# Six groups of modulation columns: from a stage of their own to pieces beside the stages of another block

### What does this kernel compute?

```python
x = first_block(x, ...)           # below; does not use c
# second block:
cond = jax.nn.silu(c)                              # (1, 1024)
mod = cond @ w_ada[l] + b_ada[l]                   # w_ada: 1024 x 6144, 24 MB
sh1, sc1, gt1, sh2, sc2, gt2 = jnp.split(mod, 6, axis=-1)
h = rms_norm(x, g_pre_mix[l]) * (1.0 + sc1) + sh1
...
x = x + gt1 * rms_norm(mix, g_post_mix[l])

def first_block(x, ...):
    for i in range(2):
        x = x + 0.5 * swiglu(rmsnorm(x, ffn_norm[i, 0]), ...)
        h = rmsnorm(x, mix_norm[i])
        x = x + (chunked_sgu(h, ...) if i == 0 else pool_mixer(h, ...))
        x = x + 0.5 * swiglu(rmsnorm(x, ffn_norm[i, 1]), ...)
    return rmsnorm(x, final_norm)
```

### What does the change do?

The stage `adaptive_columns` is gone. A `Modulations` object holds its buffers from the start; each of six stages of the first block gets a part that it begins (loads and multiplies one sixth at the stage's end, in PSUM bank 7) and the next stage gets one that has begun (ScalarE copies the rows, TensorE turns them, VectorE writes the columns). A SwiGLU stage both turns one group and begins another; the spatial gate and the mixer turn one in their first projection and begin one in their last. Units are loaded into one new buffer and three places that are idle in the stage, so the ring is not used for them. The final norm turns the last group; the norms' sums move from bank 7 to bank 6.

```diff
 # dense_down
         def _(sp):
             weights.issue(sp)
+            if part is not None:
+                part.load(sp, range(4))
             if following is not None:
                 following.issue(sp)
 ...
+                if u == 1 and norm is not None and part is not None:
+                    part.turn(pe)
+            if part is not None:
+                part.multiply(pe)
 # feed_forward, sync engine
             ahead.issue(sp)
+            if part is not None:
+                part.load(sp, (0,))
+                sp.wait_ge(*K.low_written(2))
+                banks.ready(sp, first_up[1][0])
+                part.load(sp, (1,))
 ...
             for u, unit in enumerate(first_down + loop_down):
                 ring.vacant(sp, unit)
                 load_down(sp, u, unit)
+            if part is not None:
+                last_up = loop_up[1][1][1]
+                sp.wait_ge(banks.full[last_up[0]], last_up[2] + trips)
+                part.load(sp, (2, 3))
 # feed_forward, TensorE
             up_parts(0, up, up_bank, 3, 2)
+            if part is not None:
+                part.turn(pe)
             with pe.Fori(0, trips) as i:
 ...
             with pe.Fori(0, down_trips) as i:
                 for u, unit in enumerate(loop_down):
                     down(i, peeled + u, unit, u)
+            if part is not None:
+                part.multiply(pe)
 # feed_forward, ScalarE (dense_up and dense_down the same)
             norm.root(act)
+            if part is not None:
+                part.read_rows(act)
 # feed_forward, VectorE (dense_up and dense_down the same)
             norm.invert(dve)
+            if part is not None:
+                part.write_columns(dve)
             with dve.Fori(0, trips) as i:
 # dense_up, TensorE
                 m.then_inc(banks.full[at[0]], 1)
+                if j == 1 and part is not None:
+                    part.turn(pe)
 # transformer_blocks
-    swiglu(K, ahead[-1], w_out[1, 1], 3 * DT, prepare(lambda: AdaptiveWeights(K, a)))
-    rmsnorm(K, K.x[:, :, :], K.x, lambda t: K.param("final_norm", t), DT)
-    adaptive_columns(K, a, ahead[-1])
+        swiglu(K, ..., prepare(lambda: UpWeights(K, spatial_columns(a))), M.beside(None, 0))
+        spatial_gate(K, a, ..., M.beside(0, None), M.beside(None, 1))
+        swiglu(K, ..., M.beside(1, 2))
+        swiglu(K, ..., M.beside(2, 3))
+        pool_mixer(K, a, ..., M.beside(3, None), M.beside(None, 4))
+        swiglu(K, ahead[-1], w_out[1, 1], 3 * DT, part=M.beside(4, 5))
+        rmsnorm(K, K.x[:, :, :], K.x, lambda t: K.param("final_norm", t), DT, modulation=M.beside(5, None))
```

More of the change, by code:

```diff
@@ L284, in transpose_tokens, with rmsnorm @@
         last.then_inc(K.banks.full[b], 1)
-def rmsnorm(K, src, dst, gain, tiles, shift=None, add_to=None, loads=None):
+def rmsnorm(K, src, dst, gain, tiles, shift=None, add_to=None, loads=None, modulation=None):
     nc = K.nc
-    bank = K.banks.take(7)
+    bank = K.banks.take(6)
+    if modulation is not None:
+        modulation.plan_first()
     chunks = 4 if tiles == DT else 1
@@ L308, in _ @@
             K.banks.ready(act, bank)
-            nc.scalar.activation(rms[:, :], K.ps[7][:, 0:S], ACT.Sqrt, bias=K.col("eps"),
-                                 scale=1.0 / (tiles * P)).then_inc(K.banks.free[7], 1)
+            nc.scalar.activation(rms[:, :], K.ps[6][:, 0:S], ACT.Sqrt, bias=K.col("eps"),
+                                 scale=1.0 / (tiles * P)).then_inc(K.banks.free[6], 1)
+            if modulation is not None:
+                modulation.read_rows(act)
         @block.tensor
@@ L317, in _ @@
             for t in range(per):
-                last = nc.tensor.matmul(K.ps[7][:, 0:S], K.ones, squares[:, t, :], start=t == 0, stop=t == per - 1)
-            last.then_inc(K.banks.full[7], 1)
+                last = nc.tensor.matmul(K.ps[6][:, 0:S], K.ones, squares[:, t, :], start=t == 0, stop=t == per - 1)
+            last.then_inc(K.banks.full[6], 1)
+            if modulation is not None:
+                modulation.turn(pe)
         @block.vector
@@ L336, in _ @@
                     nc.vector.scalar_tensor_tensor(dst[:, t, :], src[:, t, :], gain(t), rstd[:, :], ALU.mult, ALU.mult)
+                if modulation is not None:
+                    modulation.write_columns(dve)
                 return
@@ L454, in issue, with dense_down @@
                 .then_inc(self.ring.loaded[unit[0]], 16)
-def dense_down(K, src, weights, finish, following=None, norm=None):
+def dense_down(K, src, weights, finish, following=None, norm=None, part=None):
     nc, ring, banks = K.nc, K.ring, K.banks
@@ L465, in dense_down @@
     out = take_accumulators(K, signals=False)
+    if part is not None:
+        part.plan_first()
+        part.plan_last()
     with ExitStack() as stack:
@@ L637, in load, with dense_up @@
                      self.weights[n].rearrange("(t p) n -> p t n", p=P)).then_inc(self.ring.loaded[unit[0]], 16)
-def dense_up(K, src, tiles, jobs, ahead_weights, norm, squares, beside=None):
+def dense_up(K, src, tiles, jobs, ahead_weights, norm, squares, beside=None, part=None):
     nc, ring, banks = K.nc, K.ring, K.banks
@@ L789, in issue, with feed_forward @@
                 self.load(sp, unit, pair * 256 + g * FF)
-def feed_forward(K, ahead, w_out, middle, finish, norm, following=None):
+def feed_forward(K, ahead, w_out, middle, finish, norm, following=None, part=None):
     nc, ring, banks = K.nc, K.ring, K.banks
@@ L836, in feed_forward @@
         h_low = stack.enter_context(nc.sbuf_tensor("h_part", [P, DT, S], F32R, allow_name_mangling=True))
+        if part is not None:
+            h_low_words = nc.alloc_sbuf_tensor_at(f"h_part_words{K.vsteps.n}", [P, DT * S], F32, offset=nc.sbuf_base - 4 * DT * S)
+            part.use([flat(K.h[:, :, :]), h_low_words[:, :], K.spare[:, :]])
         hid_high = stack.enter_context(nc.sbuf_tensor("hidden_high", shape, F32R, allow_name_mangling=True))
@@ L1007, in dve, with swiglu @@
         split_hidden(K, pair, hid, high, low)
-def swiglu(K, ahead, w_out, norm_at, following=None):
+def swiglu(K, ahead, w_out, norm_at, following=None, part=None):
     norm = LateNorm(K, lambda t: K.param("ffn_norm", norm_at + t))
     with K.nc.sbuf_tensor([P, 2, 4, S], F32) as gated:
-        feed_forward(K, ahead, w_out, SiluGate(K, gated), add_residual(K, 0.5), norm, following)
+        feed_forward(K, ahead, w_out, SiluGate(K, gated), add_residual(K, 0.5), norm, following, part)
     K.gelus.done(FF // 256)
@@ L1185, in spatial_columns, with spatial_gate @@
     return [a["a_w_in"][0][:, j * 256:(j + 1) * 256] for j in range(16)]
-def spatial_gate(K, a, ahead, following):
+def spatial_gate(K, a, ahead, following, begun, begins):
     nc, banks = K.nc, K.banks
@@ L1219, in spatial_gate @@
         dense_up(K, K.h, DT, jobs, ahead, LateNorm(K, lambda t: K.param("mix_norm", t), rows=True), v[:, 0, :].rearrange("p (t s) -> p t s", t=DT),
-                 column_gelu)
+                 column_gelu, begun)
         w_out = DownWeights(K, a["a_w_out"][0], tiles)
@@ L1293, in spatial_gate, with pool_mixer @@
         K.scaled.done(1)
-        dense_down(K, u, w_out, add_residual(K), following)
-def pool_mixer(K, a, w_in, later):
+        dense_down(K, u, w_out, add_residual(K), following, part=begins.use([flat(K.h[:, :, :]), v[:, 0, :], v[:, 1, :]]))
+def pool_mixer(K, a, w_in, later, begun, begins):
     nc, banks = K.nc, K.banks
     windows = (2, 4, 8, 16)
-    with nc.sbuf_tensor([P, DT, S], F32) as p, nc.sbuf_tensor([P, DT, S], F32) as y:
+    with nc.sbuf_tensor([P, DT, S], F32) as p, nc.sbuf_tensor([P, DT, S], F32) as y, nc.sbuf_tensor([P, DT * S], F32) as room:
         w_out = DownWeights(K, a["b_w_out"][0], DT)
         following = later()
-        dense_down(K, K.h, w_in, store_scaled_to(K, p), norm=LateNorm(K, lambda t: K.param("mix_norm", DT + t), bank=7))
+        dense_down(K, K.h, w_in, store_scaled_to(K, p), norm=LateNorm(K, lambda t: K.param("mix_norm", DT + t), bank=6),
+                   part=begun)
         grp_in = nc.alloc_semaphore("group_weights_loaded")
@@ L1353, in pool_mixer @@
         K.scaled.done(4)
-        dense_down(K, y, w_out, add_residual(K), following)
-    return following
-class AdaptiveWeights:
-    PAIRS = DT // 2
+        dense_down(K, y, w_out, add_residual(K), following,
+                   part=begins.use([flat(K.h[:, :, :]), flat(p[:, :, :]), room[:, :]]))
+    return following
+class Modulations:
+    GROUPS, PAIRS, BANK = 6, DT // 2, 7
     def __init__(self, K, a):
[L1363 to L1378, removed]
@@ L1381, in adaptive_columns @@
[L1381 to L1441, removed]
-            nc.vector.tensor_copy(repeated[:, :, :], cond[:, :].unsqueeze(2).broadcast_to([P, DT, 32]))\
-                .then_inc(K.scaled.sem, 1)
-            for g, at in enumerate(turned_at):
-                banks.ready(dve, at)
-                sums = K.ps[at[0]][:, 0:256].rearrange("p (h j x) -> p j h x", h=2, j=4)
```

(116 more changed lines are left out.)

### What does the profiler show before the change?

The page is one execution under the profiler, slowest core; times in us unless marked ns, Lnnn a source line. Parts: engine busy times, 40 slices in busy tenths (PEclk is TensorE's granted clock), DMA queues, the critical chain, the costliest instruction groups (busy, mean ns, idle before and its releaser), DMA issues. The chain is left out here.

```text
span 3098.8 us, 44340 instructions
## 1 busy us (share of the span) xinstructions
PE 2711.4 (87%) x18088; PEld 2080.8 (67%) x18088; DVE 1416.0 (46%) x1957; ACT 889.4 (29%) x964; POOL 8.6 (0%) x13
## 2 busy tenths in 40 slices
PE   7999899999899758458999999999999799776987
PEld 6999799999799736345444444444444488666987
DVE  5644466465566223643334322212222448155893
ACT  4434344353244211321111211212121352123341
POOL 0000000000000000000000000000000000000000
PEclk9999899999999868577999999999999899888998
DMA  5653535455435560128999999999999624322441
GB/s 183 242 165 110 204 109 203 150 184 211 150 121 204 209 268 1 55 61 364 416 416 416 416 417 415 417 417 417 417 416 418 236 94 128 132 106 82 136 176 68
DMA packets 278878, 724.10 MB, mean 234 GB/s; under 512 B 18913, under 2 KB 177196, under 8 KB 243788
## 3 DMA queue, kind: packets, MB, share of 16 engines
q1 hardware_dynamic: 278434, 722.34, 61.4%
q10 hardware_dynamic: 330, 0.10, 0.0%
HBM read 721.35 MB, written 1.05 MB: 233 GB/s over the span
## 5 line engine op out<-in xcount | busy, mean ns | idle before, releaser
L614 PE MATMUL bank<-h_high,weight_parts 128*128 128x256 f32 x4352 | 782.8, 283 | 10.2 <-DVE weight_parts L602 10.0
L614 PEld LDWEIGHTS bank<-h_high,weight_parts 128*128 128x128 f32 x4352 | 672.3, 190 | 12.2 <-issue 11.8
L602 DVE TENSOR_TENSOR weight_parts<-weight_slots,weight_parts 128x2048 fp32r<-128x2048 f32 x208 | 472.5, 2288 | 258.7 <-ACT weight_parts L596 258.4
L596 ACT ACTIVATE weight_parts<-weight_slots 128x2048 fp32r<-128x2048 f32 x208 | 394.0, 1910 | 380.0 <-DMA weight_slots<-in_ffn_w_in 111.5
L2305 PE MATMUL bank<-weight_slots,item_x 128*64 128x512 f32 x2176 | 475.8, 595 | 0.7 <-ACT item_x L2378 0.7
L614 PE MATMUL bank<-h_part,weight_parts 128*128 128x256 f32 x1680 | 473.2, 282 | 0.0
L2461 DVE TENSOR_TENSOR expert_sum_then_keys<-bank,expert_sum_then_keys 128x512 f32<-128x512 f32 x136 | 84.5, 683 | 623.5 <-PE bank L2344 623.5
L2305 PEld LDWEIGHTS bank<-weight_slots,item_x 128*64 128x64 f32 x2176 | 153.6, 137 | 298.7 <-issue 297.8
L614 PE MATMUL bank<-hidden_high,weight_parts 128*128 (+1 forms) x1760 | 318.8, 283 | 5.7 <-DVE weight_parts L602 5.7
L614 PEld LDWEIGHTS bank<-h_part,weight_parts 128*128 128x128 f32 x1680 | 318.6, 190 | 0.1
L614 PEld LDWEIGHTS bank<-hidden_high,weight_parts 128*128 128x128 f32 x1760 | 273.4, 190 | 6.0 <-issue 6.0
(11 more groups left out here) (477 smaller groups left out, 2749.1 us busy)
## 6 DMA issues: line engine op xcount, KB each, us to landing
weight_slots<-in_w_mlp SPq DMA_DIRECT2D x408, 1024.0 KB, 20.6
weight_slots<-in_ffn_w_in SPq DMA_DIRECT2D x88, 1024.0 KB, 5.1
weight_slots<-in_ffn_w_out SPq DMA_DIRECT2D x44, 1024.0 KB, 7.2
weight_slots<-in_w_ada SPq DMA_DIRECT2D x24, 1024.0 KB, 13.2
weight_slots<-in_ffn_w_up SPq DMA_DIRECT2D x22, 1024.0 KB, 5.2
weight_slots<-in_a_w_in SPq DMA_DIRECT2D x16, 1024.0 KB, 6.3
weight_slots<-in_w_in SPq DMA_DIRECT2D x16, 1024.0 KB, 5.6
weight_slots<-in_ffn_w_down SPq DMA_DIRECT2D x11, 1024.0 KB, 6.3
```

What stands on the lines that cost most here:

```text
L596: K.nc.scalar.activation(high, source, ACT.Copy).then_inc(K.high_written.sem, 1)
L602: K.nc.vector.tensor_tensor(low, place, high.bitcast(F32), ALU.subtract)\
L614: m = K.nc.tensor.matmul(out, stationary[a], moving[b], start=start and n == 0, stop=stop and n == 2, **flags)
```

### How fast was the old version?

| | |
|---|---|
| time, median of 3 runs | 3094.13 us (3093.34 to 3097.77) |
| profiled execution, own time | 3100.69 us |
| its span in the trace | 3098.8 us |
| TensorE busy | 2711.4 us (87%) |
| VectorE busy | 1416.0 us (46%) |
| ScalarE busy | 889.4 us (29%) |
| mean granted TensorE clock | 0.933 |
| DMA, mean over the span | 234 GB/s |
| modulation weights | 24 transfers of 1 MB |

### What happened to the run time?

The edit saved 1.6% of the run time.

The kernel takes 3048.32 us (median of 4 runs, 3045.83 to 3051.47) against 3095.34 us before (3093.34 to 3097.77): the ratio is 0.9844 with a 95% interval of 0.9831 to 0.9858, 47 us faster. The change was forecast as faster by 30 us, 3064 us, and the measured time lies just under the range.

The account below looks back on a forecast made before the run. The prediction took the modulation as a DMA-bound stage that nothing overlaps, on the path that sets the end. Its terms, -54 + 6 + 17 + 1 = -30 us, gave 3064 us, range 3050 to 3080.

Parts of the forecast that it names:

- The stage that goes: Between the first block's norm and the second's: removing the modulation stage, bound by DMA, takes 54.2 us off the path.
- the last group's columns: At the final norm: the last turn hides in the norm, but writing its columns costs about 1 us.
- The multiplications at the stage ends: At six stage ends: 64 records take 3.2 us, each end delays the hand-over about 1 us, 6 in all.
- The turn in the next stage: At five stages' starts: VectorE waits for the turn, TensorE for the split, about 3.5 us each, 17 us.
- the pace of the unchanged work: Matmuls that the diff leaves alone: the forecast's sum has no term for a change in their pace.
- A TensorE that stays warmer: Across stage ends: a TensorE clock that stays higher could give back some time; no size given.
- The rival of a slower kernel: Six stages: 24 MB compete with their own weights, stalls reach 10 us instead of 4.5, 3100 us; slower has chance 0.03.

### Why was the prediction right in its terms and wrong in its sum?

**The main cause.** The 47 us by which the kernel became faster are the stage that was removed, 54 us, less some 21 us for its pieces, plus a gain of about 15.5 us that nobody asked for: the new buffers push the first block's local buffers 10592 bytes further in SBUF, and there 73 instead of 69 of TensorE's matmuls of the down units touch 8 us, at the same granted clock of 1.00. The shift alone, put into the kernel before as an unused buffer, made the six stages 15.8 us shorter (999.3 against 1015.1) and the kernel 19 us faster (ratio 0.9937, 0.992 to 0.9953). With the shift taken out of the kernel after, its own buffers moved above all others, the six stages are 15.5 us longer than with it, and the second block begins 32.3 us earlier than before instead of 48.3; that kernel took 3061.62 us, inside the forecast range of 3050 to 3080, against 3099.09 beside it. The whole times of the two, 19 and 37 us, add up to more than the 47, which were measured beside another median of the kernel before, 3095.34 us. The stages' lengths do add up: 15.8 less by the shift and 14.8 more by the pieces, 0.7 less with both. How the place of a buffer comes to change the pace is not shown.

**The stage that goes: right.** It was forecast that the norm of the second block moves up by 54.2 us relative to the first block's norm. The two norms' first additions of squares, the first block's before and after:

```profile
1059.00 2.14 DVE L326 TENSOR_TENSOR squares<-squares 128x512 f32<-128x512 f32 x3 [1.49 <-ACT squares L307]
```

```profile
1064.63 2.14 DVE L332 TENSOR_TENSOR squares<-squares 128x512 f32<-128x512 f32 x3 [2.58 <-ACT squares L309]
```

To those of the second block it was 65.6 us (1059.00 to 1124.60) and is 11.7 (1064.63 to 1076.30): 53.9 us, with the last group's columns, forecast at 1 us, already taken off.

**The multiplications at the stage ends: right.** Forecast were 3.2 us of TensorE work at each of six ends, of which 1 us delays the next stage. Measured are 3.7 us and 1.1 us, 6.6 us in all.

**The turn in the next stage: right in net size, with two parts that the forecast only named.** It was forecast that VectorE waits for the turn and TensorE then for VectorE's split, 3.5 us in each of five stages, 17 us. In the third SwiGLU stage the wait on TensorE's side is 2.92 us, and in the kernel without the shift all six stages together grew by 14.8 us. That is 3.0 us for each of the five in the mean, but they are not alike: from 0.8 us in the second SwiGLU stage to 4.6 in the spatial gate, for which no cause was looked for. The clock worked in both directions around the turn. These are windows over the beginning of the third SwiGLU stage, of the kernel before and then after (us, PE busy and records, PEld, DVE, ACT, POOL, granted clock, DMA share, GB/s):

```profile
589.00:597.00 8.00, 4.40 (x19) 3.55 (x18) 6.42 (x15) 4.02 (x6) 0.00 (x0) 0.82 0.06 18
597.00:601.60 4.60, 4.60 (x22) 4.01 (x21) 4.60 (x4) 4.55 (x4) 0.00 (x0) 0.94 0.01 4
601.60:607.40 5.80, 5.80 (x44) 5.59 (x43) 5.30 (x4) 5.27 (x4) 0.00 (x0) 1.00 0.00 0
```

```profile
594.00:602.00 8.00, 7.19 (x33) 6.14 (x34) 7.88 (x13) 7.93 (x10) 0.00 (x0) 1.00 0.41 131
602.00:609.00 7.00, 6.90 (x55) 6.45 (x53) 2.36 (x2) 3.09 (x2) 0.00 (x0) 1.00 0.46 152
609.00:613.00 4.00, 1.18 (x5) 1.19 (x6) 3.94 (x4) 3.19 (x2) 0.00 (x0) 0.81 0.00 0
613.00:619.00 6.00, 6.00 (x46) 6.00 (x45) 5.57 (x7) 4.24 (x3) 0.00 (x0) 0.84 0.00 0
```

Before, TensorE stood still for 3.60 us at the hand-over and began the stage with a mean clock of 0.82. With the multiplication in the gap it begins at 1.00, and the first unit by parts ends 14.6 us after the stage's start instead of 16.1. Then comes the wait for the split, and behind it the mean clock is 0.81 and 0.84, between the levels of 1.2 and 2.4 GHz, until it is back. In this stage the gain of 1.5 us and the loss nearly cancel: without the shift it grew by 3.5 us, little more than the turn (0.38 us) and the wait (2.92 us) by themselves. With the turn moved behind the up units in the SwiGLU stages, VectorE writes the columns without a wait; that kernel takes 3038.7 us, a ratio of 0.9799 against 0.9844, and its second block begins 9.5 us earlier.

**The step that failed: the pace of the unchanged work.** The sum took every matmul that the diff leaves alone to last as long as before, and had no term for it. The down units' matmuls started 113.4 ns apart instead of 120.0, which is 14 of the 15.5 us that the forecast lacks (528 matmuls in each of four stages). "A TensorE that stays warmer" was the only way named in which more could be gained, and it is not the one: the clock is 1.00 on both sides. New buffers ahead of a stage's buffers change the addresses of all of them; that followed from the diff, but its price, 6% of the down units' pace, could not be read from the rows.

By the Trainium skill, page "SBUF — State Buffer", section "SBUF: two separate sides", engines contend in SBUF only at the port pair that VectorE and GpSimd share: "PE, ACT, and DVE's dedicated pair never wait on anyone." The trace agrees: in the kernel before 69 records touch each 8 us of the down units, whether VectorE and ScalarE are busy in them for 5.25 and 1.92 us or for none, and with a DMA share of 0.00 or 1.09. So the slower pace is not a wait for another engine or for transfers.

**The rival of a slower kernel** was that 24 MB more of transfers within the stages hold up their own weights until the stalls reach 10 us a stage. No stage shows that: without the shift the most that a stage grew is 4.6 us, and the sum of the six grew by 14.8 us, near the 17 forecast for the turns alone.

### What carries over to other kernels?

A short stage bound by its transfers can be cut up and hung onto the ends of stages that have DMA to spare; price each piece by what the hand-over then waits for, and put steps that nobody needs yet where no engine queues behind them (here the second block began 9.5 us earlier). When a change adds or moves buffers, look at the pace of the unchanged matmuls first, by the distance of their starts at a granted clock of 1.00; a shift by an unused buffer of the same size separates that effect from the change itself. Do not expect the next kernel to win from such a shift: here it was luck, and taking the shift out again cost 15.5 us in the stages.

### What did the runs show of the hardware?

- With operands shifted by 10592 bytes in SBUF the same float32r matmuls ran at another pace at full clock: their starts lie 113.4 instead of 120.0 ns apart (73 instead of 69 records touch 8 us), constant through a stage's down units, and this in both directions. A shift by 32 bytes gave 118.7 to 120.0. Two of four stages of one kernel ran at 117.8 with the addresses, weight slots and banks that gave 113.4 elsewhere. Which address bits matter, and what else does, stays open.
- That pace did not depend on the other engines' work or on transfers: in the kernel before, 69 records touch 8 us with VectorE and ScalarE busy for 5.25 and 1.92 us or for none, and at a DMA share of 0.00 or 1.09.
- Four matmuls of 32 columns each, which fill the four quarters of one bank's partitions, follow each other closely: 64 records over eight input tiles took 3.7 us, 57 ns a record, though one record is shown as 379 ns long.
- A wait of 2.92 us on TensorE was followed by a mean granted clock of 0.81 over 4 us, the wait's end included, and 0.84 over the next 6 us.
